# The meta keys' share of the values, contracted over 128 partitions in place of 32

**Profile.** How to read it: one execution, slowest core, us unless ns; L and a number is a source line. 1 busy time by engine, 2 the same in 40 slices (tenths; PEclk the granted TensorE clock), 3 DMA queues, 4 the chain that set the end, 5 groups by cost and what they waited for, 6 DMA issues and landing times.

```text
span 2062.8 us, 30994 instructions
## 1 busy us (share of the span) xinstructions
PE 1986.6 (96%) x11858; PEld 1703.2 (83%) x11858; DVE 1058.8 (51%) x1616; ACT 736.9 (36%) x1158; POOL 62.1 (3%) x112
## 2 busy tenths in 40 slices
PE   6999988999999999999999999999998989999998
PEld 5777766888887888887899999989898879999886
DVE  4666665666425355552535554555555455444433
ACT  4333332333124233232335545555532243223322
POOL 2000000000002000000100000000000010000000
PEclk8999988999999999999999999999999999999999
DMA  5322212222233233223222222222222313333331
GB/s 157 73 62 69 61 41 62 72 71 65 88 114 97 86 92 90 86 89 113 82 82 75 70 83 63 82 63 72 63 62 64 110 41 112 92 92 92 92 110 53
DMA packets 244005, 167.30 MB, mean 81 GB/s; under 512 B 5294, under 2 KB 231702, under 8 KB 243911
## 3 DMA queue, kind: packets, MB, share of 16 engines
q1 hardware_dynamic: 242224, 160.98, 27.5%
q10 hardware_dynamic: 1286, 4.23, 0.6%
q0 software_dynamic: 400, 0.72, 0.1%
HBM read 163.81 MB, written 2.10 MB: 80 GB/s over the span
## 4 chain that ended last, share of the span: by engine, by line
PE 77%; issue 18%; DVE 3%; ACT 1%; POOL 0%; ACTq 0%; POOLq 0%; DVEq 0%
PE pj L1580 9%; PE pj L1582 9%; PE pj L1581 9%; PE pj L1153 5%; PE pj L1152 5%; PE pj L1154 5%; PE zz L1153 2%; PE zz L1152 2%; PE zz L1154 2%; PE pj L1209 2%; PE zz L1209 2%; PE pj L1211 2%; PE pj L1210 2%; PE zz L1211 2%; PE zz L1210 2%
## 5 line engine op out<-in xcount | busy, mean ns | idle before, releaser
L1857 DVE TENSOR_TENSOR w_lo<-raw,w_hi 128x1024 fp32r<-128x1024 f32 x299 | 365.5, 1222 | 314.6 <-ACT w_hi L618 309.7
L618 ACT ACTIVATE w_hi<-raw 128x1024 fp32r<-128x1024 f32 x299 | 314.6, 1053 | 210.0 <-PE tr L1211 139.9
L1580 PE MATMUL pj<-x_hi,w_hi 128*128 128x258 f32 (+1 forms) x1280 | 368.1, 288 | 4.4 <-issue 4.4
L1582 PE MATMUL pj<-x_hi,w_lo 128*128 128x258 f32 (+1 forms) x1280 | 361.8, 283 | 0.0
L1581 PE MATMUL pj<-x_lo,w_hi 128*128 128x258 f32 (+1 forms) x1280 | 361.8, 283 | 0.0
L1152 PE MATMUL pj<-x_hi,w_hi 128*128 128x512 f32 x760 | 308.8, 406 | 5.3 <-ACT m_cvin L787 3.7
L1153 PE MATMUL pj<-x_lo,w_hi 128*128 128x512 f32 x760 | 303.4, 399 | 0.0
L1154 PE MATMUL pj<-x_hi,w_lo 128*128 128x512 f32 x760 | 300.8, 396 | 0.0
L1580 PEld LDWEIGHTS pj<-x_hi,w_hi 128*128 128x128 f32 x1280 | 241.5, 189 | 8.7 <-issue 4.8
L1581 PEld LDWEIGHTS pj<-x_lo,w_hi 128*128 128x128 f32 x1280 | 241.9, 189 | 0.8
L1582 PEld LDWEIGHTS pj<-x_hi,w_lo 128*128 128x128 f32 x1280 | 242.1, 189 | 0.0
(11 more groups left out here) (557 smaller groups left out, 3525.5 us busy)
## 6 DMA issues: line engine op xcount, KB each, us to landing
raw<-in_l_w_in_dram SPq DMA_DIRECT2D x113, 512.0 KB, 4.0
raw<-in_w_in_dram SPq DMA_DIRECT2D x64, 512.0 KB, 4.1
raw<-in_w_up_gate_dram SPq DMA_DIRECT2D x44, 512.0 KB, 3.8
raw<-in_l_w_out_dram SPq DMA_DIRECT2D x32, 512.0 KB, 3.6
raw<-in_w_down_dram SPq DMA_DIRECT2D x22, 512.0 KB, 3.5
raw<-in_w_proj_conv_dram SPq DMA_DIRECT2D x8, 512.0 KB, 4.1
raw<-in_w_proj_attn_dram SPq DMA_DIRECT2D x8, 512.0 KB, 4.2
raw<-in_w_out_dram SPq DMA_DIRECT2D x8, 512.0 KB, 3.5
```

What stands on the lines that cost most here:

```text
L618: act.activation(w_hi[:, slot], raw[:, slot], ACT.Copy).then_inc(hi_done, 1)
L1580: pe.matmul(dst, w_hi[:, slot, k, :], hi[:, k, tok], start=(k == 0), stop=False)
L1582: ins = pe.matmul(dst, w_lo[:, slot, k, :], hi[:, k, tok], start=False, stop=(k == KD - 1))
L1857: dve.tensor_tensor(w_lo[:, slot], raw[:, slot], w_hi[:, slot].bitcast(F32), ALU.subtract).then_inc(lo_done, 1)
```

**Timings so far.**

| | us |
|---|---|
| three timed runs | 2063.57, 2067.83, 2068.09 |
| their median | 2067.83 |
| the profiled execution | 2064.51 |
| its span | 2062.8 |
| PE busy | 1986.6 (96%) |
| DVE busy | 1058.8 (51%) |
| ACT busy | 736.9 (36%) |
| DMA queues on 16 engines, mean | 81 GB/s |

**Task.**

```python
N_META = 16
SB_HEAD_DIM = 64
SB_HEADS = 16
def stick_breaking_attention(q, k, v):
    bounds = [(0, N_META)] + [(s, min(s + Q_BLOCK, seq_len))
                              for s in range(N_META, seq_len, Q_BLOCK)]
    for q0, q1 in bounds:
        qb = q[:, q0:q1]
        kb = k[:, :q1]
        vb = v[:, :q1].astype(jnp.float32)
        z = jnp.einsum("bqhd,bkhd->bhqk", qb, kb,
                       preferred_element_type=jnp.float32) * scale
        causal = s_idx < t_idx
        log_beta = jax.nn.log_sigmoid(z)
        log_fail = jnp.where(causal, log_beta - z, 0.0)
        survive = lax.cumsum(log_fail, axis=3, reverse=True) - log_fail
        a = jnp.where(causal, jnp.exp(log_beta + survive), 0.0)
        o = jnp.einsum("bhqk,bkhd->bqhd", a, vb)
```

**Patch.**

`s_vmp` and `s_aTm` get 128 partitions. Partitions 32 to 127 are set to zero once, by two memsets on DVE at step 3 of pair 0, and stay zero, since the copies that fill the tiles write the first 32 partitions only. L1628 itself isn't edited: it takes both tiles whole, so it now contracts over 128 partitions, 96 of them zero. Its product is the same.

```diff
-        s_vmp = sb(w_, "s_vmp", [2 * NM, 2, P])
+        s_vmp = sb(w_, "s_vmp", [P, 2, P])
...
-        s_aTm = sb(w_, "s_aTm", [2 * NM, P])
+        s_aTm = sb(w_, "s_aTm", [P, P])
...
-                dve.tensor_copy(s_aTm[:], aux[0:2 * NM, 0, 512 - P:512])
+                dve.tensor_copy(s_aTm[0:2 * NM, :], aux[0:2 * NM, 0, 512 - P:512])
...
                     if t == 3:
                         dve.wait_ge(MX["vturned"], p + 1)
+                        if first:
+                            dve.memset(s_vmp[:], 0.0)
+                            link(dve.memset(s_aTm[:], 0.0))
                         if prev2:
                             dve.wait_ge(MX["pv"], (p - 1) * NT)
-                        dve.tensor_tensor(s_vmp[:, par, :], rb[0:2 * NM, 0, 0:P], own_head[:], ALU.mult)
+                        dve.tensor_tensor(s_vmp[0:2 * NM, par, :], rb[0:2 * NM, 0, 0:P], own_head[:], ALU.mult)
```

**Forecast.** TensorE was taken to set the time up to 1484 us of the mixer. Only the exits counted: 26 x 0.19 + 0.27 = 5.2 us off the median 2067.83 gives 2062.6 us, range 2056 to 2067.

**After the run.** New time over old: 0.9982, so close to no change.

| | before | changed |
|---|---|---|
| median us (20 runs each) | 2064.60 | 2061.07 |
| lowest to highest | 2061.92 to 2068.44 | 2058.00 to 2063.83 |
| profiled execution | 2064.51 | 2063.82 |
| its span | 2062.8 | 2062.1 |

The ratio is 0.9982, with a 95% interval of 0.9975 to 0.9989: 3.7 us less, between 2.3 and 5.2 (the two medians differ by 3.5). The forecast was 5.2 us less, 2062.6, with a range of 2056 to 2067. The three runs shown ahead had a median of 2067.83; over 20 it is 3.2 us lower. So the forecast started too high and took off too much, the two errors partly cancel, and that it came within 1.5 us is luck. The difference is the thing to compare, and there 5.2 lies at the very end of the interval. The profiled execution of the changed kernel took 2063.82 us, at the top of its runs, so less is gained in its trace than in the median.

A forecast was written before the change was run, and what follows sets the result against it.

The forecast's parts named there:

- Step 1: L1628 over 128 rows in place of 32 takes no longer: 0 us, at most 0.6 us were no load hidden.
- Step 2: From L1628 to L1580's load, the pause goes: 0.19 us at 26 exits and 0.27 at a slow one, 5.2 us.
- Step 3: From L1626's 64 columns into L1628, the pause and open load stay: 0 us, or 6.4 us gained were it free.
- Step 4: Two memsets on DVE in the first pair hide in idle time: 0 us, or 0.6 us once if uncovered.
- Rival (A): The pause behind L1628 belongs to something else and stays: 2067.8 us, or 2064 among the low runs; chance 0.12.
- (B): Entry to and exit from L1628 both come free: 11.6 us less, 2056.2 us; chance 0.10.
- Rival (C): Behind the mixer, more long falls of the clock at 1.7 us each; slower from the fourth, 2069.4 us; chance 0.04.
- the prediction's sign for a total that falls short: If pairs shorten by 0.76 us but the total not by about 5, the rest was given back behind 1484 us.

The follow-up runs named there:

- the second comparison: The changed kernel run once more beside the kernel before on the same chip: 2059.84 against 2063.71 us, ratio 0.9976 (0.9966 to 0.9987).

**Why the prediction was right, and where it was off.**

- **What bounds the kernel.** Held. The exits' savings up to 1484 us came off one for one: a pair of heads in the loop without a turn took 57.92 us in place of 58.68, 0.76 less, as was forecast.
- **Step 1, rows cost nothing.** Held: 0.22 us for a second call over 32 and over 128 rows. The load lasts 189 ns in place of 184, hidden.
- **Step 2, the exit.** The size held to the hundredth: 0.23 in place of 0.42 us, 0.44 in place of 0.73 at the lower clock. What failed is the sentence that the two exits at the loop's turn give nothing, as "there the emptying runs inside the wait". True of the exit, but the term was put at 0 when its sign was open: in the profiled runs each turn became 1.5 to 1.6 us longer by a fall of the clock. The time was short of the sum by about 1.5 us: 3.7 were measured where 5.2 were forecast and, in the second comparison, 3.9 by the medians and 5.0 by the ratio. Neither interval alone excludes 5.2; that the clock took some of it is shown by the written-out kernels and by the mean granted clocks.
- **Step 3, the entry.** Held: 0.20 us behind L1626 as before; leaving L1628 out and giving it L1626's shape show that the border is between the 64-column and the full shape.
- **Step 4, the memsets.** Held: 0.27 and 0.17 us, hidden in an idle time that is 1.39 us still.
- **Rival (A)** fell with the first trace: the load of L1580 starts at 1097.83 us with the last matmul of L1628, on the same 128 rows. The Trainium skill, TensorE: Matmul & The Clock Gate, on what overlaps and what doesn't, has a load overlap only where its row group differs; the measurement decides against that here. **(B)** fell with the entry's pause. The Trainium skill, TensorEngine Tiling (Array Packing), Key Properties, says that a change of tiling mode drains TensorE; every run here agrees, if 96 rows are taken as the mode of 128.
- **Rival (C)** named the right mechanism, falls of the clock that come elsewhere because everything comes earlier, at the right price of 1.7 us, but looked for them behind the mixer, and so did the prediction's sign for a total that falls short. There the traces went both ways, 1.1 us lost in the first and 1.9 gained in the second. The falls that came in both traces were in the loop's turns, where the forecast had read a granted clock of 1.00 and taken it as a property of the place. (C) was also written only as a way to a slower kernel, with a chance of 0.04, when one or two falls were likely and belonged in the forecast itself.
- **The median.** 2067.83 came from three runs that spread over 4.5 us. With 20 runs it is 2064.6, near the profiled 2064.51. That put the forecast 3.2 us too high, the difference was forecast some 1.5 us too large, and what is left is a forecast of 2062.6 that is 1.5 us above the result.

**What to carry to other kernels.**

A small matmul between full-size ones costs its shape as well as its time: look at whether the next load starts under it or behind it, and if its rows can be padded with zeros into the full shape, the padding is free and a border goes. Count borders, not rows, since giving a matmul its neighbour's shape may only move the border. When TensorE has idle gaps of some 2 us, an edit that only shifts them in time can win or lose some 1.5 us at each. With the gaps taken out (here a loop written out), the same edit gave 6.6 us, of which its exits account for 5.5, in place of 3.9.

**What the runs showed of the hardware that was not expected.**

- A matmul over 96 rows leaves no pause ahead of one over 128 (L1580 0.12 us in the chain), one over 64 leaves all of it (0.32 us).
- Idle times of 1.9 to 2.4 us between the same instructions are followed by a fall of the granted clock or not, by when they begin: at the first turn of eight traces none followed where the idle time began 210.8 to 210.9 us behind an earlier fall, and one did at 208.9 to 209.0 and at 212.2, with 32 rows and with 128.
- The turn of TensorE's loop took 1.9 to 2.5 us of idle time with one L1628 a block, over 32 or 128 rows, and 2.4 to 4.1 us in three kernels with one call more in each block; written out in full, the kernel was 3.6 us faster with 32 rows and 6.3 with 128, and from 1076 to 1480 us of the 32-row one TensorE waited for nothing.
